# A hybrid recurrence and attention layer pair on one core: the opening rebuilt around feature-major squares, sliced first weights and early products of ones

## The chip, the core and the metric

The kernel runs on one core of a Trainium2 chip. TensorE multiplies matrices, VectorE (DVE in the rows), ScalarE (ACT) and GpSimd (POOL) work elementwise, and SyncE's queue (SPq) issues most transfers. The metric is the device time in microseconds (us) of one execution. Of the kernel before there are three runs, 985.83 to 986.24 us, with a median of 985.9 us.

## The reference, cut to what matters

Two layers are computed for 1024 prompt positions and 8 decode positions, 1032 columns in all, with 1024 features. The first is a gated linear recurrence (HGRN2) of 8 heads, the second a sliding-window attention. The opening of the first layer is this:

```python
def _rmsnorm(x, g):
    xf = x.astype(F32)
    r = lax.rsqrt(jnp.mean(xf * xf, axis=-1, keepdims=True) + NORM_EPS)
    return (xf * r * g.astype(F32)).astype(x.dtype)

def _hgrn2_layer(h, s0, norm_g, w_in, lb, gnorm, w_out):
    B, T, _ = h.shape
    u = _rmsnorm(h, norm_g) @ w_in
    q, f, i, g = jnp.split(u, [HG_KEY_DIM, 2 * HG_KEY_DIM, 2 * HG_KEY_DIM + HG_VAL_DIM], axis=-1)
    q = jax.nn.silu(q.astype(F32)).reshape(B, T, HG_HEADS, HG_HEAD_K)
    ...
    o, s_new = _chunked_gated_recurrence(q, k, v, log_f, s0.astype(F32))
```

## The kernel before, in words

The stream x stands feature-major: eight tiles `A[:, k, :]` of 128 features by 1032 columns. Products are made at fp32 accuracy from two cut parts each. ScalarE writes the high part of a tile of x times the norm's gain (`XH`), VectorE the rest of it (`XL`, line 1285). For a weight block, ScalarE writes the high part (`WH`, line 826) and GpSimd the rest (`WL`, line 682). One block of 128 output features is made in three "units" of 344 columns. A unit has 24 matmuls: for each of the eight k one each of WH with XH, WH with XL, and WL with XH.

The norm's scale per column is applied afterwards, when VectorE takes a unit out of PSUM (`evacuate`, line 1152, times `RB`), so that the products can start before the scale is known. Units are numbered through; block n has the units 3n to 3n+2. Only block 0 is different: its three units advance together, tile by tile of x, as the tiles land. Behind it TensorE runs unit after unit. In turn `it` of the head loop stand nine slots, each with one unit and one piece of recurrence work of the head before.

For the scale, the kernel before loads x a second time, position-major (`xt`, eight tiles of 128 positions by 1024, and `xs` for the decode positions). ScalarE and VectorE square and sum four tiles each (lines 920 and 1292), ScalarE takes Ln and Exp of the 9 columns of sums, and TensorE spreads them over the partitions by nine matmuls with the identity (`spread_scale`, lines 1764 and 1769), ahead of slot 5 of turn 0, which holds unit 5. ScalarE copies the result into `RB`.

Each engine carries out its list in the order in which the program is written, and engines wait for one another by semaphores: `x_hi_act` and `x_lo` count the cut tiles of x, `hi_done` and `lo_pool` the cut weights, `unit_done` finished units, `unit_read` evacuated ones, `rb_done` the scale. A bank of PSUM is taken again for a unit when its earlier unit has been evacuated; this holds from unit 6 on.

In turn 1, slot 0, TensorE runs unit 9 and then `diagonal(0)` (line 1701), which needs the queries that VectorE makes in `first_query(0)` (lines 1208 to 1212). In slot 1 it runs unit 10 and then `level(0, 1)` (line 1716). That one waits for `upd_k`: GpSimd has to make the products of gates (line 702) and update the keys (line 713), behind the rest part of weight block 5 (line 682).

Of the kernel before, what the change touches and what calls it, by code (L numbers as in the profile page):

```python
# [20 lines left out]
D = 1024  # L21
# [112 lines left out]
def build(nc, ctx, ins, outs):  # L134
    fp32, fp32r, bf16, u8 = mybir.dt.float32, mybir.dt.float32r, mybir.dt.bfloat16, mybir.dt.uint8
    ALU, ACT = mybir.AluOpType, mybir.ActivationFunctionType
    AX = mybir.AxisListType
    x_d, w_d, gain_d, lbl_d, st_d, lmask_d, imask_d, ident_d, cs_d, amask_d, smask_d, sink_d, sinks_d, kc_d, vc_d, xt_d, xs_d = ins
    y_d, stp_d, sts_d, kwin_d, vwin_d = outs
# [56 lines left out]
    lb2 = sb("lb2", [P, HEADS, 2], fp32, ra)  # L196
    XT = (K[1], VD, VK, KTT, FP, FG, QU, VH[:].rearrange("p c w -> p (c w)"))
    XS = ST[0:DEC].rearrange("p c w -> p (c w)")
    SUM, RSTD = RAWF[:, 0:NC + 1], RAWF[:, 32:32 + NC + 1]
    SQN, RN = K[0], FG  # L200
# [54 lines left out]
    def sem(name):  # L255
        return ctx.enter_context(nc.semaphore(name))
# [4 lines left out]
    lb_done = sem("lb_done")  # L261
    xt_in = [sem(f"xt_in{c}") for c in range(NC)]
    lbl_in = sem("lbl_in")
    x_hi_act = sem("x_hi_act")
    x_lo = sem("x_lo")
    sq_done = sem("sq_done")
    rstd_done = sem("rstd_done")
    spread = sem("spread")
    rb_done = sem("rb_done")
# [130 lines left out]
    def half(i):  # L400
        return slice(i * 512, (i + 1) * 512)
# [271 lines left out]
    def _(pool):  # L673
# [47 lines left out]

        for n in range(2):
            rest_part(n)
        pool.wait_ge(masks_in, 16 * 3)
# [82 lines left out]
    @block.scalar  # L807
    def _(act):
        nc.scalar.preload_act_table_set("natural_log_exp_and_others")
        link = [0]  # L810
# [106 lines left out]
        act.wait_ge(setup_dve, 1)
        for c in range(NC // 2):
            act.wait_ge(xt_in[c], 16)
            nc.scalar.activation(XT[c][:, 0:D], XT[c][:, 0:D], ACT.Square, accum_out=SUM[:, c:c + 1]).then_inc(sq_done, 1)  # L920
            if c == 2:
                act.wait_ge(setup_dve, 2)
                nc.scalar.activation(lbw[:, 1], lbw[:, 1], ACT.Exp).then_inc(lbl_exp, 1)
        act.wait_ge(xt_in[NC - 1], 32)
        nc.scalar.activation(XS, XS, ACT.Square, accum_out=SUM[0:DEC, NC:NC + 1]).then_inc(sq_done, 1)
        act.wait_ge(sq_done, NC + 1)
        nc.scalar.activation(SUM, SUM, ACT.Ln, scale=1.0 / D, bias=eps[:]).then_inc(sq_done, 1)
        act.wait_ge(sq_done, NC + 2)
        nc.scalar.activation(RSTD, SUM, ACT.Exp, scale=-0.5).then_inc(rstd_done, 1)
# [209 lines left out]
    def _(dve):  # L1139
# [129 lines left out]
        def apply_gate(m):  # L1269
# [32 lines left out]
        nc.vector.tensor_scalar(lb2[:, :, 1], lb2[:, :, 0], -1.0, 1.0, ALU.mult, ALU.add).then_inc(lb_done, 1)  # L1302
        dve.wait_ge(rb_done, 3)
        dve.wait_ge(masks_in, 16 * 3)
        dve.wait_ge(setup_dve, 3)

        for it in range(HEADS + 1):
            r = it - 1
            for slot in range(9):
                j, i = divmod(slot, 3)  # L1310
                if slot == 0 and it:
                    dve.wait_ge(k_done, it)
                if slot == 3 and it:
# [21 lines left out]
                if it == HEADS and slot >= 2:  # L1335
                    apply_norm(slot - 2)
# [301 lines left out]
    def _(pe):  # L1638
# [119 lines left out]

        def spread_scale():

            pe.wait_ge(rstd_done, 1)
            pe.wait_ge(masks_in, 16 * 3)
            for c in range(NC):
                ins = nc.tensor.matmul(R[c // 4][:, (c % 4) * P:(c % 4 + 1) * P], RSTD[:, c:c + 1].broadcast_to([P, P]),
                                       ident[:], start=True, stop=True)
                if c % 4 == 3:
                    ins.then_inc(spread, 1)
            pe.wait_ge(rb_done, 1)
            nc.tensor.matmul(R[0][:, 0:DEC], RSTD[0:DEC, NC:NC + 1].broadcast_to([DEC, P]), ident[0:DEC, 0:DEC],
                             start=True, stop=True).then_inc(spread, 1)  # L1770
# [324 lines left out]
```

## Time and profile before

| | |
|---|---|
| median of three runs | 985.9 us |
| span of the profiled execution | 984.2 us |
| TensorE busy | 962.7 us (98%) |
| VectorE, ScalarE, GpSimd busy | 577.2, 380.9, 406.1 us |
| first product of x, spreading of the scale, first unit behind it | 7.85, 30.37, 32.73 us from the span's start |

The profiled execution is one execution; its span leaves out 1.7 us that the device time of the median run has besides. Times in the rows count from the start of the span. The opening is about the first 58 us of it.

### The profile page before, as it was taken

The page shows a single profiled execution, that of the slowest core. Times are in us where ns is not written, and L with a number is a line of the kernel's source. Part 1 is how long each engine was busy: PE and PEld are TensorE (multiplying, and loading weights), DVE is VectorE, ACT ScalarE, POOL GpSimd, SP SyncE. Part 2 cuts the span into 40 slices and gives each one's busy share as a digit, 9 for nine tenths or more (in the row PEclk, how much of TensorE's full clock was granted, in tenths as well). Part 3 has the DMA queues.
Part 4 walks back from the last instruction along what each step waited for, and adds up shares of the span by engine and source line. Part 5 has one row for each costly group of instructions (what it writes and reads, how often), then busy time and mean ns, then how long its engine had stood idle before and what let it go on. Part 6 is the DMA issues. An engine that isn't in the chain of part 4 may idle for free.

```text
span 984.2 us, 23595 instructions
## 1 busy us (share of the span) xinstructions
PE 962.7 (98%) x9958; PEld 902.2 (92%) x9958; DVE 577.2 (59%) x1195; ACT 380.9 (39%) x766; POOL 406.1 (41%) x295
## 2 busy tenths in 40 slices
PE   6999999999999999999999999999999999999996
PEld 6989999999999999899999999999998888788896
DVE  6455555555464645656942234456667857977635
ACT  7521322231313133424432223442127767866423
POOL 2265455454536363512225541441104534445343
PEclk9999999999999999999999999999999989999999
DMA  9521222223131312332324422321112222332104
GB/s 362 181 66 54 82 69 66 78 58 92 43 111 26 110 45 91 111 110 66 135 80 151 156 88 82 117 66 59 49 43 82 71 65 78 120 101 73 47 30 144
DMA packets 52921, 89.96 MB, mean 91 GB/s; under 512 B 15720, under 2 KB 34760, under 8 KB 52688
## 3 DMA queue, kind: packets, MB, share of 16 engines
q1 hardware_dynamic: 52528, 88.10, 27.9%
q8 instruction: 79, 1.29, 0.5%
q10 hardware_dynamic: 288, 0.35, 0.1%
q14 instruction: 26, 0.21, 0.1%
HBM read 70.80 MB, written 17.64 MB: 90 GB/s over the span
## 4 chain that ended last, share of the span: by engine, by line
PE 92%; DMA 3%; DVE 1%; SPq 1%; ACT 1%; issue 1%; POOL 0%; DVEq 0%; ACTq 0%
PE G L1657 64%; PE G L1954 9%; PE R L1716 3%; PE R L1885 2%; PE R L1899 2%; DMA ST<-xs 2%; PE R L1738 1%; PE R L1727 1%; PE R L1919 1%; PE R L1741 1%; PE R L1929 1%; PE R L1657 1%; PE R L1688 1%; PE R L1747 1%; DMA FG<-head_scales 1%
## 5 line engine op out<-in xcount | busy, mean ns | idle before, releaser
L1657 PE MATMUL G<-XH,WH 128*128 128x344 f32 x1160 | 377.4, 328 | 7.9 <-ACT XH L915 7.9
L1657 PE MATMUL G<-XL,WH 128*128 128x344 f32 x1160 | 370.3, 322 | 1.5 <-DVE XL L1285 0.8
L1657 PE MATMUL G<-XH,WL 128*128 128x344 f32 x744 | 235.6, 320 | 0.0
L1657 PEld LDWEIGHTS G<-XH,WH 128*128 128x128 f32 x1160 | 218.3, 189 | 16.2 <-issue 12.8
L1657 PEld LDWEIGHTS G<-XL,WH 128*128 128x128 f32 x1160 | 218.1, 189 | 4.6 <-issue 3.2
L682 POOL TENSOR_TENSOR WL<-WR,WH 128x1024 fp32r<-128x1024 f32 x40 | 103.3, 2582 | 159.8 <-ACT WH L826 159.8
L1657 PEld LDWEIGHTS G<-XH,WL 128*128 128x128 f32 x744 | 139.7, 188 | 0.0
L1657 PE MATMUL G<-XL,WL 128*128 128x344 f32 x416 | 133.3, 320 | 0.0
L826 ACT ACTIVATE WH<-WR 128x1024 fp32r<-128x1024 f32 x58 | 61.2, 1056 | 182.8 <-PE G L1657 156.7
L713 POOL TENSOR_TENSOR K<-K,FP 128x512 f32<-128x512 f32 x48 | 76.7, 1597 | 91.1 <-PE R L1716 91.1
L759 POOL TENSOR_TENSOR SP<-SP,small 128x1024 f32<-128x1024 f32 (+1 forms) x32 | 57.2, 1787 | 115.1 <-DVE small L1506 115.1
L1657 PEld LDWEIGHTS G<-XL,WL 128*128 128x128 f32 x416 | 78.2, 188 | 0.8 <-issue 0.6
L1054 ACT ACTIVATE SP<-SP,small 128x256 f32<-128x256 f32 (+1 forms) x128 | 61.7, 483 | 32.7 <-DVE small L1495 32.7
L676 POOL TENSOR_TENSOR WR<-WR,gain 128x1024 f32<-128x1024 f32 x18 | 37.5, 2086 | 61.6 <-DMA WR<-w 61.5
L1657 PE MATMUL G<-GR,WH 128*128 128x344 f32 x192 | 61.3, 320 | 0.0
L1657 PE MATMUL G<-GR,WL 128*128 128x344 f32 x192 | 61.3, 319 | 0.0
L1657 PE MATMUL G<-AR,WH 128*128 128x344 f32 x192 | 61.3, 319 | 0.0
L1495 DVE CUSTOM_DVE_ANT_0 SP<-R,amask,sink 128x256 f32<-128x256 f32 (+1 forms) x128 | 52.1, 463 | 3.5 <-PE R L1885 3.0
L1954 PE MATMUL G<-XL,WH 128*128 128x344 f32 x144 | 48.0, 334 | 0.4 <-DVE AR L1614 0.4
L1152 DVE TENSOR_TENSOR RAWQ<-G,RB 128x344 f32<-128x344 f32 x24 | 12.4, 516 | 60.0 <-PE G L1657 60.0
L1954 PE MATMUL G<-XL,WL 128*128 128x344 f32 x144 | 46.1, 320 | 0.0
L1954 PE MATMUL G<-AR,WH 128*128 128x344 f32 x144 | 46.0, 319 | 0.0
(272 smaller groups left out, 1719.2 us busy)
## 6 DMA issues: line engine op xcount, KB each, us to landing
WR<-w SPq DMA_DIRECT2D x58, 512.0 KB, 3.8
A<-x SPq DMA_DIRECT2D x8, 516.0 KB, 7.3
FG<-head_scales SPq DMA_DIRECT2D x8, 516.0 KB, 3.6
RESO<-x SPq DMA_DIRECT2D x8, 516.0 KB, 4.7
h_spill<-H SPq DMA_DIRECT2D x8, 516.0 KB, 2.9
gate_spill<-EV SPq DMA_DIRECT2D x24, 172.0 KB, 2.0
RES<-h_spill SPq DMA_DIRECT2D x24, 172.0 KB, 2.8
SS<-states SPq DMA_DIRECT2D x8, 512.0 KB, 5.4
```

Source lines behind the costliest of these rows:

```text
L676: nc.gpsimd.tensor_tensor(WR[:, n % 3], WR[:, n % 3], gain[:, kind, :].unsqueeze(2).broadcast_to([P, KT, P]), ALU.mult).then_inc(gained, 1)
L682: nc.gpsimd.tensor_tensor(WL[:, n % 3], WR[:, n % 3], WH[:, n % 3].bitcast(fp32), ALU.subtract).then_inc(lo_pool, 1)
L713: nc.gpsimd.tensor_tensor(low, low, decay(l, 1).unsqueeze(2).broadcast_to([P, SEQ // (2 * h), h]), ALU.mult).then_inc(upd_k, 1)
L759: nc.gpsimd.tensor_tensor(sp_, sp_, small[:, q % 2, 4, :].unsqueeze(2).broadcast_to([P, 4, keys.stop - keys.start]), ALU.mult).then_inc(p_ ...
L826: nc.scalar.activation(WH[:, n % 3], WR[:, n % 3], ACT.Copy).then_inc(hi_done, 1)
L1054: nc.scalar.activation(SP_[q % 2][:, i, keys], SP_[q % 2][:, i, keys], ACT.Exp, bias=sm[:, 0, i:i + 1], scale=-1.0, accum_out=sm[:, 2, i:i ...
L1495: ins = nc.vector.tensor_tensor_reduce(out=SP_[q % 2][:, i, keys], in0=ps[:, keys], in1=amask[:, keys], scale=1.0, scalar=sink[:, h + i:h ...
L1657: return nc.tensor.matmul(U[unit_bank(NU * n + i)][:, 0:TU], w[:, n % 3, k, :], x[:, seg(i)], start=(k == 0 and p == 0), stop=(k == KT - 1 ...
L1716: ins = nc.tensor.matmul(b[v * w + shift:v * w + w - h + shift, first // 2:(first + w) // 2].rearrange("p (n h) -> p n h", h=h), K[r % 2][ ...
L1885: ins = nc.tensor.matmul(R[v][u:u + 64, 2 * P * jj + u:2 * P * jj + u + 192], pair(A, q)[rows, jj, u:u + 64], KNEG[rows, tok.start + u:tok ...
L1899: ins = nc.tensor.transpose(R[2 + u][:, cols], SP_[q % 2][rows, i, kb * P:(kb + 1) * P], ident[rows, rows])
L1954: return nc.tensor.matmul(G[unit_bank(u)][:, 0:TU], wt[:, k, :], x, start=(w == 0), stop=(w == 11))
```

## The change

- TensorE first runs 14 matmuls of a tile of ones with itself (`WARM`), whose result is not used, as soon as VectorE has set the ones.
- The first weight block is loaded and cut in two pieces, k 0 to 1 ahead of the first tile of x and k 2 to 7 behind it. The gains are loaded through ScalarE's queue.
- The second, position-major load of x is gone. Squares are made of the feature-major tiles: of k 0 to 2 by GpSimd, between the rest parts of weight blocks 0 and 1, of k 3 to 7 by ScalarE behind the cut of weight block 1. VectorE adds the eight square tiles into one, in seven adds behind its eight cuts `XL`. TensorE sums over the partitions with two matmuls of ones of 512 columns and one of 8. The place, ahead of unit 5, stays.
- ScalarE takes Ln of the three results, then Exp of all 1032 columns, and has `RB` for all partitions.
- `first_query(0)` stands ahead of the evacuation of unit 9, and no more behind it.

```diff
@@ SyncE
-        sp.dma_start(gain[:], gain_d).then_inc(const_in, 16)
-        load_weights(0)
+        sp.dma_start(WR[:, 0, 0:2], w_d[0][:, 0:2]).then_inc(first_in, 16)
         for k in range(KT):
             sp.dma_start(A[:, k, :], x_d[:, k, :]).then_inc(x_in[k], 16)
+            if k == 0:
+                sp.dma_start(WR[:, 0, 2:KT], w_d[0][:, 2:KT]).then_inc(raw_in0, 16)
...
-        for c in range(NC):
-            sp.dma_start(XT[c][:, 0:D], xt_d[:, c]).then_inc(xt_in[c], 16)
-        sp.dma_start(XS, xs_d).then_inc(xt_in[NC - 1], 16)
@@ GpSimd
-        for n in range(2):
-            rest_part(n)
+        rest_part(0)
+        for k in range(SQ_POOL):
+            pool.wait_ge(x_in[k], 16)
+            nc.gpsimd.tensor_tensor(SQX[k][:], A[:, k, :], A[:, k, :], ALU.mult).then_inc(sqx_pool, 1)
+        rest_part(1)
@@ ScalarE
         prepare(1)
...
+        for k in range(SQ_POOL, KT):
+            nc.scalar.activation(SQX[k][:], A[:, k, :], ACT.Square).then_inc(sqx_act, 1)
+            if k == SQ_POOL:
                 act.wait_ge(setup_dve, 2)
                 nc.scalar.activation(lbw[:, 1], lbw[:, 1], ACT.Exp).then_inc(lbl_exp, 1)
...
         prepare(2)
+        act.wait_ge(setup_dve, 1)
+        act.wait_ge(sumx_done, 1)
         for i in range(2):
-            act.wait_ge(spread, i + 1)
-            nc.scalar.activation(RB[:, half(i)], R[i][:], ACT.Copy).then_inc(rb_done, 1)
+            nc.scalar.activation(RB[:, half(i)], R[i][:], ACT.Ln, scale=1.0 / D, bias=eps[:])
+        chained(nc.scalar.activation(RB[:, SEQ:T], G[0][:, SPARE], ACT.Ln, scale=1.0 / D, bias=eps[:]))
+        nc.scalar.activation(RB[:], RB[:], ACT.Exp, scale=-0.5).then_inc(rb_done, 1)
@@ VectorE, behind the eight cuts XL
-        for c in range(NC // 2, NC):
-            dve.wait_ge(xt_in[c], 32 if c == NC - 1 else 16)
-            nc.vector.tensor_tensor_reduce(out=XT[c][:, 0:D], in0=XT[c][:, 0:D], in1=XT[c][:, 0:D], scale=1.0, scalar=0.0,
-                                           op0=ALU.mult, op1=ALU.add, accum_out=SUM[:, c:c + 1]).then_inc(sq_done, 1)
+        for k in range(1, KT):
+            dve.wait_ge(sqx_pool, min(k + 1, SQ_POOL))
+            if k >= SQ_POOL:
+                dve.wait_ge(sqx_act, k + 1 - SQ_POOL)
+            if k > 1:
+                dve.wait_ge(sqx_sum, k - 1)
+            nc.vector.tensor_tensor(SQX[0][:], SQX[0][:], SQX[k][:], ALU.add).then_inc(sqx_sum, 1)
...
+                if slot == 0 and r == 0:
+                    first_query(r)
                 evacuate(9 * it + slot, i, (RAWF, RAWQ, RAWV)[j])
@@ TensorE
+        def input_sums():
+
+            pe.wait_ge(sqx_sum, KT - 1)
+            for i in range(2):
+                nc.tensor.matmul(R[i][:], ones[:], SQX[0][:, half(i)], start=True, stop=True)
+            nc.tensor.matmul(G[0][:, SPARE], ones[:], SQX[0][:, SEQ:T], start=True, stop=True).then_inc(sumx_done, 1)
             pe.wait_ge(masks_in, 16 * 3)
+        pe.wait_ge(ones_set, 1)
+        for _ in range(WARM):
+            nc.tensor.matmul(G[2][:, 0:P], ones[:], ones[:], start=True, stop=True)
```

The change makes two lists of elementwise work longer. On GpSimd, the opening of the list before, from its first weight cut to the keys of head 0, is this; `K_66` is `K[0]`, `K_72` is `K[1]`, and `FP`, `DECC` are products of gates:

```order
L682 TENSOR_TENSOR WL<-WR,WH 128x1024 x6
L702 TENSOR_TENSOR FP<-FG 128x512
L702 TENSOR_TENSOR FP<-FP 128x256
L702 TENSOR_TENSOR FP<-FP 128x128
L702 TENSOR_TENSOR FP<-FP 128x64
L702 TENSOR_TENSOR FP<-FP 128x32
L702 TENSOR_TENSOR FP<-FP 128x16
L702 TENSOR_TENSOR DECC<-FP 128x8
L703 COPY DECC<-FG 128x8
L713 TENSOR_TENSOR K_66<-K_66,FG 128x512
```

In the changed kernel the same place of GpSimd's list reads so; L727 is the squaring of a tile of x:

```order
L684 TENSOR_TENSOR WL<-WR,WH 128x1024
L727 TENSOR_TENSOR K_66<-A 128x1032
L727 TENSOR_TENSOR K_72<-A 128x1032
L727 TENSOR_TENSOR VD<-A 128x1032
L684 TENSOR_TENSOR WL<-WR,WH 128x1024 x5
L704 TENSOR_TENSOR FP<-FG 128x512
```

Three squares have come between the rest parts of weight blocks 0 and 1; nothing else of the list has moved.

On VectorE, the changed kernel has this from the cuts of x to the first evacuation (the rows ahead of it set ones, banks and a constant):

```order
L1287 SCALAR_TENSOR_TENSOR XL<-A,gain,XH 128x1032 x8
L1290 TENSOR_TENSOR lbw<-lbw 128x8
L1298 TENSOR_TENSOR K_66<-K_66,K_72 128x1032
L1298 TENSOR_TENSOR K_66<-K_66,VD 128x1032
L1298 TENSOR_TENSOR K_66<-K_66,VK 128x1032
L1298 TENSOR_TENSOR K_66<-K_66,KTT 128x1032
L1298 TENSOR_TENSOR K_66<-K_66,FP 128x1032
L1298 TENSOR_TENSOR K_66<-K_66,FG 128x1032
L1298 TENSOR_TENSOR K_66<-K_66,RAWV 128x1032
L1299 MEMSET AT 128x1024
```

In the place of the seven adds the kernel before has four squarings with a running sum (line 1292), each over 128x1024 of one tile. The adds are a chain through one tile, and each has two inputs in SBUF.

## Rows read from the trace of the kernel before

**Rows 1.** The page, busy us of an engine, share of the span, instructions.

```profile
PE 962.7 (98%) x9958; PEld 902.2 (92%) x9958; DVE 577.2 (59%) x1195; ACT 380.9 (39%) x766; POOL 406.1 (41%) x295
```

**Rows 2.** Chain that ended last, 0 to 60 us: start us, us, what.

```profile
13.08 15.40 DMA ST<-xs
...
30.37 2.05 PE R L1764 x16
...
32.73 3.98 PE R L1657 x24
36.71 15.11 PE G L1657 x96
51.82 1.50 issue
53.32 0.92 PE R L1701 x60
...
58.22 0.66 PE R L1716 x50
```

**Rows 3.** Timeline of TensorE, block 0: start us, us, what, count.

```profile
7.85 1.20 PE L1657 MATMUL G<-XH,WH 128*128 128x344 f32 x3 [7.85 <-ACT XH L915]
...
10.87 1.06 PE L1657 MATMUL G<-XH,WH 128*128 128x344 f32 x3
...
11.73 1.06 PE L1657 MATMUL G<-XH,WL 128*128 128x344 f32 x3
...
22.49 0.32 PE L1657 MATMUL R<-XH,WH 128*128 128x344 f32 x1
```

**Rows 4.** Timeline of ScalarE, GpSimd and VectorE, 5 to 21 us.

```profile
5.20 1.06 ACT L826 ACTIVATE WH<-WR 128x1024 fp32r<-128x1024 f32 x1 [3.18 <-DMA WR<-w]
6.55 4.94 ACT L915 ACTIVATE XH<-A,gain 128x1032 fp32r<-128x1032 f32 x4 [0.30 <-DMA A<-x]
...
6.33 2.36 POOL L682 TENSOR_TENSOR WL<-WR,WH 128x1024 fp32r<-128x1024 f32 x1 [5.89 <-ACT WH L826]
17.94 2.54 POOL L682 TENSOR_TENSOR WL<-WR,WH 128x1024 fp32r<-128x1024 f32 x1 [9.25 <-ACT WH L826]
...
7.83 1.96 DVE L1285 SCALAR_TENSOR_TENSOR XL<-A,gain,XH 128x1032 fp32r<-128x1032 f32 x1 [4.05 <-ACT XH L915]
...
14.52 3.69 DVE L1285 SCALAR_TENSOR_TENSOR XL<-A,gain,XH 128x1032 fp32r<-128x1032 f32 x3
```

**Rows 5.** Timeline of VectorE and GpSimd at 476 us and at 518 us.

```profile
475.65 1.22 DVE L1271 TENSOR_TENSOR VD<-VD,K 128x1032 f32<-128x1032 f32 x1
476.91 3.31 DVE L1274 TENSOR_TENSOR A<-A,VD 128x1032 f32<-128x1032 f32 x1
...
476.29 2.84 POOL L682 TENSOR_TENSOR WL<-WR,WH 128x1024 fp32r<-128x1024 f32 x1 [7.62 <-ACT WH L826]
...
518.66 1.94 DVE L1402 TENSOR_TENSOR XH<-H,XL 128x1032 fp32r<-128x1032 f32 x1
...
519.47 3.38 POOL L682 TENSOR_TENSOR WL<-WR,WH 128x1024 fp32r<-128x1024 f32 x1
```

**Rows 6.** Groups by line and form: xcount, busy us, mean ns, idle before.

```profile
L747 POOL TENSOR_TENSOR SQA<-SQA,SQ 128x1032 f32<-128x1032 f32 x7 | 16.8, 2405 | 44.4 <-ACT SQ L996 44.4
L996 ACT ACTIVATE SQ<-H 128x1032 f32<-128x1032 f32 x8 | 8.4, 1048 | 0.0
```

**Rows 7.** Timeline of TensorE at 590 us, matmuls of ones.

```profile
590.67 1.90 PE L1846 MATMUL R<-SQA,ones 128*128 128x344 f32 x6
```

**Rows 8.** Timeline of GpSimd, 49 to 58 us.

```profile
49.28 2.40 POOL L682 TENSOR_TENSOR WL<-WR,WH 128x1024 fp32r<-128x1024 f32 x1 [5.98 <-ACT WH L826]
...
56.19 1.53 POOL L713 TENSOR_TENSOR K<-K,FG 128x512 f32<-128x512 f32 x1
```

**Rows 9.** Stretches: us, busy us (count) by engine, PEclk (granted clock), DMA share, GB/s.

```profile
804.00:805.00 1.00, 1.00 (x8) 0.92 (x7) 0.34 (x2) 0.58 (x3) 0.00 (x0) 1.00 0.32 116
806.00:808.00 2.00, 2.00 (x10) 1.85 (x11) 0.00 (x0) 0.00 (x0) 0.96 (x1) 0.50 0.03 8
```

More of the change, by code:

```diff
@@ L53 @@
 GATE_UNITS = NU * HEADS
+SQ_POOL = 3
+WARM = 14
+SPARE = slice(512 - DEC, 512)
 def turn_groups(it):
@@ L137, in build @@
     AX = mybir.AxisListType
-    x_d, w_d, gain_d, lbl_d, st_d, lmask_d, imask_d, ident_d, cs_d, amask_d, smask_d, sink_d, sinks_d, kc_d, vc_d, xt_d, xs_d = ins
+    x_d, w_d, gain_d, lbl_d, st_d, lmask_d, imask_d, ident_d, cs_d, amask_d, smask_d, sink_d, sinks_d, kc_d, vc_d = ins
     y_d, stp_d, sts_d, kwin_d, vwin_d = outs
@@ L196, in build @@
     lb2 = sb("lb2", [P, HEADS, 2], fp32, ra)
-    XT = (K[1], VD, VK, KTT, FP, FG, QU, VH[:].rearrange("p c w -> p (c w)"))
-    XS = ST[0:DEC].rearrange("p c w -> p (c w)")
-    SUM, RSTD = RAWF[:, 0:NC + 1], RAWF[:, 32:32 + NC + 1]
+    SQX = (K[0], K[1], VD, VK, KTT, FP, FG, RAWV)
     SQN, RN = K[0], FG
@@ L261, in build @@
     lb_done = sem("lb_done")
-    xt_in = [sem(f"xt_in{c}") for c in range(NC)]
+    first_in = sem("first_in")
+    first_hi = sem("first_hi")
+    ones_set = sem("ones_set")
+    sqx_pool = sem("sqx_pool")
+    sqx_act = sem("sqx_act")
+    sqx_sum = sem("sqx_sum")
     lbl_in = sem("lbl_in")
@@ L265, in build @@
     x_lo = sem("x_lo")
-    sq_done = sem("sq_done")
-    rstd_done = sem("rstd_done")
-    spread = sem("spread")
+    sumx_done = sem("sumx_done")
     rb_done = sem("rb_done")
@@ L808, in _ @@
     def _(act):
+        act.dma_start(gain[:], gain_d).then_inc(const_in, 16)
         nc.scalar.preload_act_table_set("natural_log_exp_and_others")
@@ L909, in gate_sigmoid @@
             nc.scalar.activation(SG[m % 2][:], GT[m][:], ACT.Sigmoid).then_inc(g_sig, 1)
-        prepare(0)
+        act.wait_ge(first_in, 16)
+        nc.scalar.activation(WH[:, 0, 0:2], WR[:, 0, 0:2], ACT.Copy).then_inc(first_hi, 1)
         act.wait_ge(const_in, 16)
@@ L915, in _ @@
             nc.scalar.activation(XH[:, k, :], A[:, k, :], ACT.Copy, scale=gain[:, GAIN_A, k:k + 1]).then_inc(x_hi_act, 1)
+            if k == 0:
+                act.wait_ge(raw_in0, 16)
+                nc.scalar.activation(WH[:, 0, 2:KT], WR[:, 0, 2:KT], ACT.Copy).then_inc(hi_done, 1)
         prepare(1)
[L917 to L921, printed above, removed]
+        for k in range(SQ_POOL, KT):
+            nc.scalar.activation(SQX[k][:], A[:, k, :], ACT.Square).then_inc(sqx_act, 1)
+            if k == SQ_POOL:
                 act.wait_ge(setup_dve, 2)
                 nc.scalar.activation(lbw[:, 1], lbw[:, 1], ACT.Exp).then_inc(lbl_exp, 1)
[L924 to L929, printed above, removed]
         prepare(2)
+        act.wait_ge(setup_dve, 1)
+        act.wait_ge(sumx_done, 1)
         for i in range(2):
-            act.wait_ge(spread, i + 1)
-            nc.scalar.activation(RB[:, half(i)], R[i][:], ACT.Copy).then_inc(rb_done, 1)
-        act.wait_ge(spread, 3)
-        nc.scalar.activation(RB[:, SEQ:T], R[0][:, 0:DEC], ACT.Copy).then_inc(rb_done, 1)
+            nc.scalar.activation(RB[:, half(i)], R[i][:], ACT.Ln, scale=1.0 / D, bias=eps[:])
+        chained(nc.scalar.activation(RB[:, SEQ:T], G[0][:, SPARE], ACT.Ln, scale=1.0 / D, bias=eps[:]))
+        nc.scalar.activation(RB[:], RB[:], ACT.Exp, scale=-0.5).then_inc(rb_done, 1)
         nc.scalar.preload_act_table_set("sigmoid_and_others")
@@ L1274, in apply_gate @@
             nc.vector.tensor_tensor(A[:, m, :], A[:, m, :], SG[m % 2][:], ALU.mult).then_inc(g_done, 1)
+        nc.vector.memset(ones[:], 1.0).then_inc(ones_set, 1)
         for b in R:
             nc.vector.memset(b[:], 0.0)
-        nc.vector.memset(ones[:], 1.0)
-        nc.vector.memset(SUM, 1.0)
         nc.vector.memset(eps[:], EPS).then_inc(setup_dve, 1)
@@ L1302, in _ @@
         nc.vector.tensor_scalar(lb2[:, :, 1], lb2[:, :, 0], -1.0, 1.0, ALU.mult, ALU.add).then_inc(lb_done, 1)
-        dve.wait_ge(rb_done, 3)
+        dve.wait_ge(rb_done, 1)
         dve.wait_ge(masks_in, 16 * 3)
@@ L1321, in _ @@
                     if slot == 0:
-                        first_query(r)
+                        if r:
+                            first_query(r)
                         for c in range(NC // 2):
@@ L1677, in open_group @@
             else:
-                pe.wait_ge(rb_done, 3)
+                pe.wait_ge(rb_done, 1)
                 pe.wait_ge(unit_read, 2 * NU)
@@ L1757, in head_sums @@
             ins.then_inc(group_done, 1)
-        def spread_scale():
-            pe.wait_ge(rstd_done, 1)
-            pe.wait_ge(masks_in, 16 * 3)
[L1763 to L1770, printed above, removed]
+        def input_sums():
[3 more added lines that the diff above has]
+            nc.tensor.matmul(G[0][:, SPARE], ones[:], SQX[0][:, SEQ:T], start=True, stop=True).then_inc(sumx_done, 1)
+            pe.wait_ge(masks_in, 16 * 3)
+        pe.wait_ge(ones_set, 1)
+        for _ in range(WARM):
+            nc.tensor.matmul(G[2][:, 0:P], ones[:], ones[:], start=True, stop=True)
         pe.wait_ge(setup_dve, 1)
-        pe.wait_ge(hi_done, 1)
+        pe.wait_ge(first_hi, 1)
         for k in range(KT):
             pe.wait_ge(x_hi_act, k + 1)
+            if k == 2:
+                pe.wait_ge(hi_done, 1)
             for i in range(NU):
@@ L1792, in _ @@
                 if it == 0 and slot == 5:
-                    spread_scale()
+                    input_sums()
                 if it or slot >= NU:
@@ L2079 @@
     }
-    arrays["xt"] = v["x_prompt"][0].reshape(NC, P, D).transpose(1, 0, 2)
-    arrays["xs"] = v["x_sample"][:, 0]
     arrays = {k: np.ascontiguousarray(a) for k, a in arrays.items()}
```

## The prediction

> **What bounds the kernel now.** I read the page first. TensorE is busy for 962.7 of the 984.2 us [rows 1], so time can be won or lost almost only where it idles, or runs slowly. The chain of waits from 0 to 60 us shows the three places of the opening. First, the chain runs through the landing of `xs`, from 13.08 to 28.48 us, and then the scale's matmuls start at 30.37 and unit 5 at 32.73 [rows 2]. TensorE itself was hardly late there: units 3 and 4 run from 22.49 [rows 3] and at 24 x 0.157 = 3.77 us each end near 30.03, so the late landing costs next to nothing. Second, at 51.82 there are 1.50 us before `diagonal(0)` [rows 2]: TensorE waits for `first_query(0)`. Third, block 0. Its first product starts at 7.85, and groups of three matmuls then start 0.86 us apart (10.87, 11.73), 0.287 us a matmul [rows 3]. Later 96 matmuls take 15.11 us, 0.157 each [rows 2]. 344 columns in 0.287 us are the 1.2 GHz level and in 0.157 nearly 2.4 GHz. TensorE idles until 7.85, then works block 0 slowly at first. At 0.157 each, the 72 matmuls take 11.3 us. Unit 3 starts at 22.49 [rows 3], so block 0 took 14.6 us, 3.3 more than at the fast level.
>
> The change goes after all three. What it adds stands on VectorE and GpSimd, so I then read their timelines side by side.
>
> **What two rows side by side show.** GpSimd's cut of weight block 0 runs from 6.33 to 8.69. VectorE's first cut starts at 7.83 and takes 1.96 us. Of the later ones three take 3.69 together, 1.2 us from one start to the next [rows 4]. 7.83 + 1.96 is 9.79, which is 1.10 behind the end of GpSimd's instruction. So VectorE's instruction stood still until GpSimd's ended. At 476 us both directions show: GpSimd asks at 476.29 while VectorE's multiply runs to 476.87, and ends at 479.13, 2.26 behind that. VectorE's next multiply was there at 476.91, 0.04 us after the first had ended, and takes 3.31, to 480.22, 1.09 behind GpSimd's end [rows 5]. The one that had been waiting went first, although VectorE had more work directly behind. The other direction stands at 519: VectorE waits from 518.66 and ends at 520.60; GpSimd, whose next instruction comes at 519.47, waits and ends at 522.85, 2.25 after VectorE [rows 5]. So they alternate, at 1.09 + 2.26 = 3.35 us a pair, where both have work with two inputs in SBUF.
>
> The Trainium skill, page "SBUF — State Buffer", section "SBUF: two separate sides", says that a VectorE instruction with two SBUF inputs and a GpSimd instruction that reads SBUF take a shared port pair as an exclusive lock for their whole length. The trace agrees (1.96 us in place of 1.2). It does not say who comes next where both wait; the rows at 476 and 519 do. A reading without the lock is the first rival below, 982.6 us, and the two differ by more than 10 us here.
>
> **The change part by part.**
>
> *Sliced weights.* Before, the first block had landed at about 5.2 and x's first tile at 6.5, about 1.3 us for 512 KB [rows 4]. With a quarter of the block ahead, the first tile lands at about 5.3 (bounds 5.0 to 5.6). XH of it takes 1.2 (four in 4.94 [rows 4]) and is ready at 6.5, and XL of it (behind, from 6.5) runs to 7.75, its full length, since GpSimd waits for the second slice: landed at 6.4, cut by 7.3 (three quarters of 1.06 [rows 4]).
>
> *VectorE's cuts against GpSimd.* This is the main term. GpSimd now has five long instructions while VectorE cuts: rest part 0, three squares, rest part 1. A square of 1032 columns with two reads is nearest to line 747, 2.41 us alone [rows 6], 2.26 when it had been waiting. GpSimd asks at 7.36 and gets its turn at 7.75. From then it always has the next one ready, and so does VectorE, since tiles of x land every 1.3 us and a pair takes 3.35. XL 1 to XL 5 each come behind one GpSimd instruction: 7.75 + 5 x 3.35 = 24.5. XL 6 and XL 7 follow freely, 2 x 1.2: 26.9. Before, XL 7 ended at 18.2 [rows 4]. Behind XL 7, TensorE has six matmuls of block 0 left, 0.94 us: block 0 ends at 27.9, not 22.49. Its faster clock is lost in waits for XL.
>
> *The adds.* After XL 7 VectorE does a tiny instruction (27.1), then seven adds of 1032 columns in a chain. Two dependent ones at 476 stand 1.26 apart [rows 5]; 7 x 1.26 = 8.8. The inputs of ScalarE are hidden: it stops after its first square until the tiny VectorE instruction, then four more at 1.05 [rows 6] end at 31.5, always ahead of the add that wants them. Behind them it cuts weight block 2 (32.5). That calls GpSimd's rest part 2 in among the adds, 2.1 more on one add. The sum is there at 27.1 + 8.8 + 2.1 = 38.0. TensorE, with units 3 and 4 behind block 0, comes at 27.9 + 7.54 = 35.4 and waits 2.6 us.
>
> *The sums.* Four passes of 512 columns at 0.29 x 512/344 = 0.43, and two tiny ones: 2.0 us. Before it was 32.73 - 30.37 = 2.36 [rows 2]. Unit 5 starts at 38.05 + 2.0 = 40.05, in place of 32.73 (32.7): **+7.4 us**.
>
> *Ln and Exp.* They are two passes over 1032 columns, about 2.1 to 2.5 us. Unit 6 needs the first evacuation, 3.8 us after the sums; 2.5 + 0.5 fits. Unit 5 is the cover; without it, up to 3.0. Before, this was a copy, so ScalarE's gates for head 0 come about 2.3 us later against TensorE, but they are wanted only at slot 7, 11 us on. Taken at 0.
>
> *Missing transfers.* 4 MB less lands before the masks and weight block 2. Nobody waited for these for long, and now nobody does.
>
> *First query.* It takes away 1.50 us at 51.82 [rows 2]. What is late next: TensorE would reach `level(0, 1)` 1.5 us earlier, at 56.7 in old time, but GpSimd's keys end at 56.19 + 1.53 = 57.72 [rows 8], and GpSimd's chain hangs on the cut of block 5 and so on the end of unit 8, which the query does not move. Of the 1.5 us 0.5 is left (58.22 to 57.72). And the three query instructions now run when GpSimd cuts block 5 at 49.28 [rows 8]: one of them goes first, and another comes between that cut and the products, while the products themselves get freer. I take 0.3 gained (bounds -0.3 to 1.5).
>
> **Sum.** +7.4 - 0.3 = +7.1 us on the span of 984.2, 991.3 us. The median of the runs is 985.9, so 993.0 us.
>
> **Rivals.** *Side by side.* If squares did not shut out VectorE, block 0 would start at 6.5, wait for WL 0 at 9.7, and run its other 63 matmuls in 9.9, to 19.6; WL 1 is there at 20.1; units 3 and 4 to 27.65, the adds by 26.9, sums to 29.65. That is 3.0 less than 32.7, with the query 3.3: 982.6 us. For it speaks that the squares read one tile only; against it all of rows 4 and 5. 0.10.
>
> *VectorE always first.* Then XL runs almost freely to about 18.5, GpSimd's squares stand behind it, and rest part 1 comes at 27 to 29. TensorE waits for WL 1 at the start of unit 3, and units 3 and 4 with the sums end at 36.7 to 38.7: +4 to +6, 990 to 992 us. In any order 8 cuts, 7 adds and 5 or 6 long GpSimd instructions must not overlap: 8.8 + 8.4 + 11.3 + 2.3 = 30.8 us from 6.5 on. 0.13, and its time lies in my range.
>
> *The clock falls back.* TensorE now works 1.4 us in each 3.35 and waits 2.6 us before the sums. At 806 us the granted clock fell from 1.00 to 0.50, the 1.2 GHz level, in a stretch of tiny matmuls of 16 columns, with TensorE counted busy [rows 9]. In block 0 the slow level costs nothing by itself: nine matmuls at 0.287 are 2.6, below 3.35. Behind block 0 the 2.6 us of waiting absorb it. If it falls at the wait, unit 5 and part of the next run slowly, 2 to 4 us more: 995 to 997. The same page of the profile has 1.50 us of waiting at 51.82 without a fall. 0.12.
>
> *Cover found.* If the exclusion costs only part (handovers that skip a square, x later than I think), 987.9 to 990 us: 0.08. No net change: 0.03.
>
> **How the numbers follow.** The forecast, 990.5 to 995, has 0.54; both slow rivals 0.25; partial cost 0.08; no change 0.03; faster 0.10. A measurement here tells about 0.2% from nothing, 2 us. Slower 0.87, same 0.03, faster 0.10. For 8 in 10 the range goes from 989 to 997: below it lie the first rival and most of the partial case, above it the worst of the clock.
>
> **What would show it.** In the changed trace: XL 1 to XL 5 at 2.5 to 3.4 us each and 3.35 apart; XL 7 ending near 27; the adds' end near 38; a wait of TensorE before the sums; unit 5 near 40; the first wait on keys about 1 us long at `level(0, 1)`. It would be wrong if XL stays at 1.2 apart, or if the adds end before 30.

## The result, and the profile after

The changed kernel takes 992.6 us in the median of six runs (990.96 to 995.26), and the kernel before 986.1 in six runs beside it: a ratio of 1.0068, with an interval of 1.0056 to 1.0081. It is slower by 6.6 us. The forecast was 993.0 us in a range of 989 to 997.

The profiled execution took 990.96 us, the shortest of the six, with a span of 989.1 against 984.2 before. The page, busy us of each engine, with [rows 1] as the row before:

```profile
PE 966.8 (98%) x9974; PEld 903.9 (91%) x9974; DVE 591.5 (60%) x1193; ACT 380.9 (39%) x761; POOL 415.7 (42%) x298
```

The shares say nothing: TensorE is at 98% in both. The chain of waits of the changed kernel, 0 to 66 us, says where the time went. It answers to [rows 2]:

```profile
2.12 5.57 DMA A<-x
...
8.90 7.79 DVE XL L1287 x4
16.69 2.68 issue
19.37 5.81 DVE XL L1287 x3
...
26.51 1.25 DVE K L1298
...
30.61 3.31 DVE K L1298
...
36.70 1.98 PE R L1771 x4
...
38.81 3.88 PE R L1665 x24
...
62.60 1.00 issue
63.61 0.72 PE R L1724 x48
```

From 8.9 to 36.7 us the chain now is VectorE's: its cuts `XL`, then the adds (line 1298; `K` is the memory that holds the square tiles). The 2.68 us marked "issue" are a cut too: VectorE's timeline has the fifth `XL` there and no idle time. Unit 5 starts at 38.81, where it started at 32.73: 6.1 us later. `level(0, 1)` starts at 63.61 against 58.22, 5.4 later: 0.7 came back in between, where the first query is. Behind that point the kernel before has 984.2 - 58.2 = 926.0 us left and the changed one 989.1 - 63.6 = 925.5. The whole loss lies in the opening.

VectorE from 10 to 31 us in the changed kernel, which answers to [rows 4]:

```profile
10.80 2.93 DVE L1287 SCALAR_TENSOR_TENSOR XL<-A,gain,XH 128x1032 fp32r<-128x1032 f32 x1
...
19.37 3.40 DVE L1287 SCALAR_TENSOR_TENSOR XL<-A,gain,XH 128x1032 fp32r<-128x1032 f32 x1
22.70 2.49 DVE L1287 SCALAR_TENSOR_TENSOR XL<-A,gain,XH 128x1032 fp32r<-128x1032 f32 x2
...
30.61 3.30 DVE L1298 TENSOR_TENSOR K<-K,FP 128x1032 f32<-128x1032 f32 x1
```

And GpSimd in the same stretch (line 684 the rest parts of the weights, line 727 the squares):

```profile
7.06 2.72 POOL L684 TENSOR_TENSOR WL<-WR,WH 128x1024 fp32r<-128x1024 f32 x1 [6.62 <-ACT WH L925]
9.75 5.75 POOL L727 TENSOR_TENSOR K<-A 128x1032 f32<-128x1032 f32 x2
15.46 2.89 POOL L727 TENSOR_TENSOR VD<-A 128x1032 f32<-128x1032 f32 x1
18.32 3.36 POOL L684 TENSOR_TENSOR WL<-WR,WH 128x1024 fp32r<-128x1024 f32 x1
...
30.42 2.40 POOL L684 TENSOR_TENSOR WL<-WR,WH 128x1024 fp32r<-128x1024 f32 x1 [8.74 <-ACT WH L832]
```

Read the two side by side. A cut of 1.2 us takes 2.93 while GpSimd squares and 3.40 while it cuts weights. The starts of the two engines' instructions follow each other at the same distance, 2.86 us: neither engine shows idle time, and each does one instruction while the other stands. Two cuts behind the last of GpSimd's instructions take 2.49 together. The fifth add (3.30) stands behind the rest part at 30.42.

TensorE follows `XL`, tile by tile. Its timeline in the changed kernel, block 0, against [rows 3]:

```profile
6.28 0.71 PE L1665 MATMUL G<-XH,WH 128*128 128x344 f32 x3 [0.24 <-ACT XH L922]
...
11.51 0.64 PE L1665 MATMUL G<-XH,WH 128*128 128x344 f32 x3
...
13.79 0.74 PE L1665 MATMUL G<-XL,WH 128*128 128x344 f32 x3 [1.17 <-DVE XL L1287]
```

The first product comes at 6.28 (7.85 before). Three matmuls behind others take 0.64 us as printed, where it was 1.06: block 0 runs at the fast level from its first product. It gains nothing, because three groups of three (1.5 us) come only every 2.86 us. The waits of the changed kernel, 0 to 65 us (us in total, times, longest), say so in two lines:

```profile
PE G L1665 <- DVE XL L1287: 6.1, 6, 1.6
...
PEld R L1771 <- DVE K L1298: 2.6, 1, 2.6
```

### The profile page after: what moved, and what is told of

Same layout as the page of the kernel before. It is cut to its first block, busy times and chain, and to the rows that moved or that the text cites. A ratio compares the mean times of both kernels' runs of the same rounds, so it can differ in the third digit from the quotient of the medians.

```text
span 989.1 us, 23620 instructions
## 1 busy us (share of the span) xinstructions
PE 966.8 (98%) x9974; PEld 903.9 (91%) x9974; DVE 591.5 (60%) x1193; ACT 380.9 (39%) x761; POOL 415.7 (42%) x298
## 3 DMA queue, kind: packets, MB, share of 16 engines
HBM read 66.57 MB, written 17.64 MB: 85 GB/s over the span
## 4 chain that ended last, share of the span: by engine, by line
PE 92%; DVE 4%; DMA 2%; ACT 1%; issue 1%; POOL 0%; SPq 0%; DVEq 0%; ACTq 0%
PE G L1665 63%; PE G L1962 9%; PE R L1724 3%; PE R L1893 2%; PE R L1907 2%; PE R L1746 1%; PE R L1735 1%; DVE XL L1287 1%; PE R L1927 1%; PE R L1749 1%; PE R L1937 1%; PE R L1665 1%; DVE K L1298 1%; PE R L1696 1%; PE R L1755 1%
```

## The experiments

Ratios are against the kernel before on the same chip, with 95% intervals. "Unit 5" and "level" are the starts of unit 5 and of `level(0, 1)` in the profiled execution. TensorE has the same list from one to the other in all kernels, so the distance tells the query's part.

| kernel | median us | ratio | unit 5 | level |
|---|---|---|---|---|
| before | 986.1 | | 32.73 | 58.22 |
| after | 992.62 | 1.0068 [1.0056, 1.0081] | 38.81 | 63.61 |
| first query alone, on the kernel before | 985.78 | 1.0002 [0.9991, 1.0013] | 32.48 | 57.39 |
| all squares on ScalarE | 987.86 | 1.0023 [1.0011, 1.0035] | 34.02 | 58.85 |
| no products of ones | 991.72 | 1.0064 [1.0049, 1.0078] | 40.56 | 65.38 |
| rest part 1 ahead of the squares | 994.45 | 1.0092 [1.0076, 1.0108] | 41.46 | 66.57 |
| no adds | 989.47 | 1.0038 [1.0024, 1.0051] | 36.72 | 61.55 |
| squares on ScalarE, rest part 2 behind the adds | 985.39 | 1.0000 [0.9991, 1.0009] | 32.01 | 56.84 |
| the same without products of ones | 984.78 | 0.9985 [0.9975, 0.9994] | 31.78 | 56.59 |
| the same with weight block 0 in one piece | 984.19 | 0.9983 [0.9974, 0.9993] | 31.21 | 56.00 |
| the same with rest part 1 on VectorE | 984.22 | 0.9986 [0.9977, 0.9994] | 31.69 | 56.52 |
| the last, no products of ones, an earlier square | 983.76 | 0.9978 [0.9969, 0.9987] | 31.23 | 56.06 |

"The same" is the kernel with the squares on ScalarE and rest part 2 behind the adds.

**1. The first query alone**, on the kernel before:

```diff
+                if slot == 0 and r == 0:
+                    first_query(r)
                 ...
-                        first_query(r)
+                        if r:
+                            first_query(r)
```

> The kernel before with one part of the change: first_query(0) stands ahead of the evacuation of unit 9. Theory (GpSimd's keys are late next): the wait of 1.50 us ahead of diagonal(0) is gone, a new one of about 1.0 us stands ahead of level(0, 1), 0.2 to 0.6 us are gained: 985.5 to 985.9 us. Rival (all of the wait is won): 984.6 us, and no wait ahead of level(0, 1).

Measured: 1.0002. In the trace `diagonal(0)` starts at 51.56 without a wait, and a wait of 1.03 us stands instead ahead of `level(0, 1)`, at 56.36. From unit 5 to the level it is 24.91 us, where it was 25.49: 0.6 gained. GpSimd ended its last key at 55.78 + 1.51 = 57.29, and the level starts at 57.39. So keys are late next, as said. A gain of 0.6 us can't be told from none in the total.

**2. All squares on ScalarE**, so that GpSimd has only the rest parts. This takes away the collision of squares and cuts, and leaves the adds:

```diff
-SQ_POOL = 3
+SQ_POOL = 0
 ...
-            if k == SQ_POOL:
+            if k == 3:
 ...
-            dve.wait_ge(sqx_pool, min(k + 1, SQ_POOL))
-            if k >= SQ_POOL:
-                dve.wait_ge(sqx_act, k + 1 - SQ_POOL)
+            dve.wait_ge(sqx_act, k + 1)
```

> The changed kernel with all eight squares on ScalarE, none on GpSimd; the small Exp stays behind the fourth square. Theory (GpSimd's squares take turns with VectorE's cuts): XL 2 to XL 7 stand 1.2 to 1.3 us apart, XL 7 ends near 17.9 in place of 25.2, rest part 1 holds VectorE to 20.2, seven adds of 1.37 and rest part 2 among them end near 32; unit 5 starts near 34 in place of 38.8, so some 4.7 us less than the changed kernel: 987 to 988.5 us. Rival (the loss is the chain of adds, or TensorE's clock, and the squares are innocent): within 1 us of the changed kernel, 992 to 993 us.

The chain of this kernel:

```profile
9.06 9.34 DVE XL L1287 x7
...
31.91 1.98 PE R L1769 x4
...
34.02 3.89 PE R L1663 x24
```

Seven cuts in 9.34 us, from 9.06 to 18.40, where the changed kernel needed from 8.90 to 25.18. The cuts end 6.8 us earlier. The tiny instruction behind them (line 1290) then stands behind rest part 1 and takes 2.38 us in place of 0.15, so the last add ends 4.8 us earlier. Of the loss of 6.1 us ahead of unit 5, 4.8 were the three squares on GpSimd. The median falls by 4.8 us too, by the ratios 4.4. TensorE idled for 3.4 us ahead of the sums here, and they still took 2.1 us at a granted clock of 1.00.

**3. No products of ones** (`WARM = 0`):

> The changed kernel without the 14 products of ones. Theory (block 0 is bound by VectorE's cuts, so TensorE's rate there is worth nothing): matmuls of block 0 at the slow level for the first k, XL 7 and the sums where they were, 992 to 993.5 us as the changed kernel. Rival (the products pay for themselves anyway): 2 to 3.5 us more, 995 to 996.

The median is 991.7, no worse than with them. Block 0 begins slowly in this kernel; its `XL` still ended at 25.24 and its last add at 36.72, the times of the changed kernel. So the products of ones bought nothing here. But the profiled execution, at 994.57 us the slowest of the six, brought something that only the rival had: it starts unit 5 at 40.56. Its windows around the sums (us, busy us and count of each engine, granted clock, DMA share, GB/s):

```profile
34.00:36.90 2.90, 0.61 (x4) 0.32 (x4) 2.50 (x3) 0.00 (x0) 0.00 (x0) 1.00 0.47 172
37.00:40.30 3.30, 3.30 (x6) 1.24 (x5) 1.35 (x5) 0.00 (x0) 0.00 (x0) 0.50 0.00 0
40.50:44.00 3.50, 3.50 (x24) 3.50 (x24) 0.79 (x2) 3.29 (x5) 0.00 (x0) 1.00 0.00 0
```

TensorE idled for 2.3 us, then the granted clock stood at 0.50, the 1.2 GHz level, for the sums: they took 3.8 us in place of 2.1. Then it was back. The same stretch of the changed kernel's profiled execution:

```profile
36.70:38.80 2.10, 2.10 (x7) 1.14 (x8) 1.48 (x5) 0.00 (x0) 0.00 (x0) 1.00 0.00 0
```

After the same wait there was no fall here. It costs 1.7 us where it happens (3.8 less 2.1).

**4. Rest part 1 ahead of the squares**, on GpSimd. It asks whether another order in the same queue loses less:

```diff
+        rest_part(1)
         for k in range(SQ_POOL):
             ...
-        rest_part(1)
```

> The changed kernel with GpSimd's rest part 1 ahead of its three squares. Theory (what must not overlap adds up, in whatever order): XL 7 ends near 18 and block 0 near 20, 7 us earlier, but the squares now stand between the adds and the last add ends at 36 to 38 as in the changed kernel, so TensorE only waits longer ahead of the sums: 992 to 995 us, the upper end if the clock falls in a wait of 8 us. Rival (only the delay of block 0 counts): unit 5 near 32, 985 to 986 us.

It is the slowest of all. GpSimd's timeline:

```profile
18.02 2.53 POOL L684 TENSOR_TENSOR WL<-WR,WH 128x1024 fp32r<-128x1024 f32 x1 [8.04 <-ACT WH L832]
20.52 3.77 POOL L728 TENSOR_TENSOR K<-A 128x1032 f32<-128x1032 f32 x2
```

And VectorE's first add:

```profile
24.39 2.85 DVE L1298 TENSOR_TENSOR K<-K,K 128x1032 f32<-128x1032 f32 x1 [3.81 <-POOL K L728]
```

`XL` ran freely and ended at 18.30. GpSimd meanwhile stood idle for 8.0 us: rest part 1 waits for ScalarE's cut of weight block 1, and the squares, whose tiles of x had long landed, stood behind it in the list. Then they had GpSimd to themselves, 1.9 us each; this is the duration alone that the trace before did not have. VectorE idled for 3.8 us until the first two were there, and its first two adds collided with the third square and with rest part 2. The last add ended at 37.41, 0.8 later than in the changed kernel. TensorE had been done long before and waited 9.0 us. The granted clock of this kernel:

```profile
32.00:36.00 4.00, 0.00 (x0) 0.00 (x0) 3.67 (x3) 0.00 (x0) 0.00 (x0) 0.50 0.12 47
36.00:41.00 5.00, 3.55 (x4) 1.51 (x5) 2.74 (x7) 0.00 (x0) 0.00 (x0) 0.50 0.00 0
```

The sums took 4.0 us at 1.2 GHz, 1.9 more. The time came as expected, but not by the reason given alone: both engines had idle time here, so this is not only the sum of what must not overlap. The order loses by GpSimd's wait for ScalarE, by the collisions that are left (3.6 us on two adds), and by the clock in the long wait. What the squares would cost VectorE without that wait, this run does not show.

**5. No adds.** The scale comes from the squares of k 0 alone; TensorE still waits for all of them. It prices the adds:

```diff
-        for k in range(1, KT):
-            ...
-            nc.vector.tensor_tensor(SQX[0][:], SQX[0][:], SQX[k][:], ALU.add).then_inc(sqx_sum, 1)
 ...
-            pe.wait_ge(sqx_sum, KT - 1)
+            pe.wait_ge(sqx_pool, SQ_POOL)
+            pe.wait_ge(sqx_act, KT - SQ_POOL)
```

> The changed kernel without the seven adds: the scale is made of the squares of k 0 alone, the other squares are made and not used. Theory (of the 6.1 us by which unit 5 is late, XL 7 and block 0 explain some 3.7, the adds the rest): TensorE comes to the sums at 34.3 and does not wait, unit 5 starts near 36.4, 2.4 us before the changed kernel, and its clock does not fall there: 989 to 990.5 us. Rival (the adds explain all of it): near 986.

The chain of this kernel goes through TensorE's own work behind the cuts:

```profile
9.39 13.87 DVE XL L1287 x5
...
23.30 4.04 PE G L1658 x24
...
36.72 3.89 PE R L1658 x24
```

Unit 5 at 36.72, 2.1 earlier, though its cuts ended at 25.65, 0.5 later than in the changed kernel, since x landed later. The median falls by 3.2 us. Most of the 11.5 us from the first add to the last were covered by the end of block 0 and by units 3 and 4; what they cost is TensorE's wait of 2.3 us. With them gone 4.0 us of loss stay, and these are the late cuts.

**6. Rest part 2 behind the adds**, with all squares on ScalarE:

```diff
         rest_part(1)
+        pool.wait_ge(sqx_sum, KT - 1)
         pool.wait_ge(masks_in, 16 * 3)
         for it in range(HEADS + 1):
```

> The kernel with all squares on ScalarE, and GpSimd's rest part of weight block 2 behind VectorE's last add. Theory (each long GpSimd instruction between VectorE's costs its length): the adds end near 30.0 in place of 31.9, unit 5 starts near 32.1; with 0.6 us from the first query some 1.2 us below the kernel before in the trace: 984 to 985.5 us. Rival (TensorE's wait for the adds is not what counts): as the kernel with all squares on ScalarE, 987.9.

Unit 5 at 32.0, 2.0 us earlier than in experiment 2 and 0.7 earlier than before; the total is level with the kernel before, 1.0000. In this profiled execution the first add waited for ScalarE's second square until 20.26, though VectorE was free at 18.4.

**7. The same without products of ones** (`WARM = 0`). Here no wait for `XL` covers a slow block 0, so it is the fair trial of them:

> The same without the products of ones. Here block 0 is no more held by VectorE, so TensorE's rate counts. Theory: block 0 runs at the slow level at first and ends near 23, 3 us later; the wait ahead of the sums takes up 1.7 of that, unit 5 starts about 0.7 to 1.5 us later: 985 to 986.5 us. Rival (the clock in block 0 is worth nothing anywhere): no difference to the kernel with them.

My theory fell. No loss: 984.78 us, 0.6 less than with them, and unit 5 at 31.78, 0.2 earlier. The rival holds. TensorE's timeline of this kernel, and then of the one with products of ones (experiment 6), each to the first matmul of unit 3:

```profile
10.96 1.13 PE L1664 MATMUL G<-XL,WH 128*128 128x344 f32 x3
11.94 0.63 PE L1664 MATMUL G<-XH,WH 128*128 128x344 f32 x3
...
20.92 0.32 PE L1664 MATMUL R<-XH,WH 128*128 128x344 f32 x1
```

```profile
7.80 0.74 PE L1664 MATMUL G<-XL,WH 128*128 128x344 f32 x3 [0.61 <-DVE XL L1288]
9.35 0.74 PE L1664 MATMUL G<-XH,WH 128*128 128x344 f32 x3 [0.81 <-ACT XH L923]
...
11.12 0.74 PE L1664 MATMUL G<-XL,WH 128*128 128x344 f32 x3 [0.35 <-DVE XL L1288]
11.69 0.63 PE L1664 MATMUL G<-XH,WH 128*128 128x344 f32 x3
...
20.79 0.43 PE L1664 MATMUL R<-XH,WH 128*128 128x344 f32 x1
```

Without them five groups of three run slowly, from 6.32 on. At 0.86 in place of 0.47 us [rows 3] that is 1.95 us more. With them the same five groups wait for cut tiles of x, 0.61, 0.81 and 0.35: 1.77 us. From 11.9 on both run alike, and unit 3 starts 0.13 us apart. I had expected a slow block 0 to be three microseconds longer; here the slow level ends after the first five groups (in experiment 10 after about seven), and their tiles come hardly faster than it works.

**8. The same with weight block 0 in one piece** (`load_weights(0)` and `prepare(0)` as before the change, and TensorE waits for `hi_done`):

> The kernel of e5_rest2_behind_adds with the first weight block loaded and cut in one piece ahead of x, as in the kernel before. Theory (block 0 is held by the landing of x, by VectorE's cuts and by rest part 1): GpSimd's rest part 0 is done by 8.7 in place of 10, XL 0 waits for it and ends near 9.8 in place of 7.7, XL 7 ends near 18.2 as with slices; unit 5 within 0.3 us of 32.0: 985 to 985.8 us. Rival (the slices are worth what they bring the first product forward): unit 5 1.3 us later.

984.19 us, below what the theory had (985 to 985.8), and unit 5 at 31.21, 0.8 earlier than in experiment 6, where the theory had it level within 0.3 and the rival 1.3 later. Neither came. The first cut of x waits for GpSimd again, but everything behind it ran earlier: ScalarE's last cut of x ended at 16.05 and VectorE's at 17.58, against 17.03 and 18.36 in experiment 6. In the kernels with slices that last cut of ScalarE's ended between 16.62 and 17.22. So the slices bring nothing. Whether they delay x, or x only landed early in this execution, is not shown: the intervals of the two ratios just overlap. The kernel of experiment 10 without slices was not tried.

**9. The same with rest part 1 on VectorE**, behind its cuts:

```diff
@@ GpSimd
-        rest_part(1)
         ...
@@ VectorE, behind the eight cuts XL
+        dve.wait_ge(hi_done, 2)
+        nc.vector.tensor_tensor(WL[:, 1], WR[:, 1], WH[:, 1].bitcast(fp32), ALU.subtract).then_inc(lo_one, 1)
```

> The kernel of e5_rest2_behind_adds, with the rest part of weight block 1 made by VectorE behind its eight cuts (about 1.2 us) in place of GpSimd (2.36 us, in which VectorE stands still). Theory: the adds start near 19.8 and end near 29.1, 0.9 us earlier; unit 5 near 31.2: 983 to 984.5 us. Rival (no shared wait there): as e5_rest2_behind_adds or later by 1.2 us.

It gave 0.3 us in the trace, not 0.9: VectorE was done at 19.9, and the first add again waited for ScalarE's second square, to 20.27. The medians are 1.2 us apart, more than the trace explains; the single runs of either kernel spread over 3 us.

**10. The best version**: experiment 9 without products of ones, and with ScalarE's first square ahead of its cut of weight block 1, so that the second is there in time:

```diff
-WARM = 14
+WARM = 0
 ...
-        prepare(1)
         for k in range(SQ_POOL, KT):
             ...
+            if k == 0:
+                prepare(1)
```

> The kernel of e9_rest1_dve without the products of ones, and with ScalarE's first square ahead of its cut of weight block 1. Theory: the adds, which there start at 20.27 behind ScalarE's second square, start near 19.9, unit 5 near 31.3 in place of 32.73 before: with the first query 2 us below the kernel before, 983 to 984 us. Rival (what is won there lands in a wait for weight block 1): 984.5 or more.

Measured: 983.76 us, 0.22% faster than the kernel before. Its chain has left VectorE:

```profile
8.95 12.68 PE G L1669 x66
21.63 7.53 PE R L1669 x48
29.17 1.94 PE R L1775 x4
...
31.23 3.89 PE R L1669 x24
```

Its last add starts at 27.84 and takes 1.23, so the sums find it ready at 29.17, by only 0.1 us: the two engines are level here. The total can't be told from experiments 8 and 9 (984.19 and 984.22). From 8.95 to 55.03 us, where the wait for keys begins, the trace shows no wait of TensorE's at all. It is 1.5 us earlier at unit 5 than the kernel before, and 2.2 at the level.

## Why the prediction was right

The total is 992.6 where 993.0 was forecast. The mechanism is as forecast, term by term below, but that the total hits within 0.4 us is luck. In the profiled execution the span grew by 4.9 us, where +7.1 was forecast: unit 5 was 1.3 us less late, the query gave 0.4 more, and 0.5 more came back behind the opening. The median of the runs lies 1.7 us above the profiled execution, which no term of the forecast has.

- **The exclusion, strictly in turn.** Right. `XL` 1 to 5 came behind one GpSimd instruction each: `XL` 1 behind the end of rest part 0 (1.9 us), `XL` 2 to 4 behind a square (2.86 us each), `XL` 5 behind rest part 1 (3.33 us). Experiment 2 shows that the squares are the cause: without them the seven cuts take 9.3 us in place of 16.3. The Trainium skill, page "SBUF — State Buffer", section "SBUF: two separate sides", gives the exclusive lock, and the runs agree (2.93 us in place of 1.2); that the two then alternate is what the rows here add. The rival side by side is refuted. So is the cover found: no handover skipped a square, and x was not late.
- **A square's price, over-sized.** I took 2.26 us in turn from line 747, an addition that reads two tiles. A square is a multiply that reads one tile twice, and takes 1.9 us alone (experiment 4); in turn it is 2.86 - 1.09 = 1.77. Three times 0.49 is 1.5 us: `XL` 7 ended at 25.2, not 26.9, with 0.2 from an earlier start.
- **The adds, under-sized.** They stand 1.37 us apart, not 1.26: 1.23 of duration and 0.13 to the next start. Without the collision the seven take 9.4 us, not 8.8. The second multiply of the pair in [rows 5] waits for a semaphore of the first too (line 1272), and yet stands only 0.04 behind its end; so the semaphore alone does not explain the 0.13, and its cause stays open. The collision with rest part 2 cost 2.06, against the 2.1 forecast. End at 36.65, forecast 38.0.
- **The sums.** 36.70 to 38.81, 2.1 against 2.0. Unit 5 at 38.81, forecast 40.05: +6.1, forecast +7.4.
- **Ln and Exp, slices, missing transfers at 0.** No run shows a cost. In the changed kernel VectorE waits 3.1 us for the scale, but TensorE works on through it without a wait; experiment 8 has the slices at nothing, or at a small loss.
- **Products of ones at 0.** Right in the total, and in the changed kernel for the reason given. But the bound on their worth, 3.3 us if block 0 hangs on TensorE's rate, was much too high: experiment 7 has no late cuts, and without them unit 3 starts 0.1 us later and unit 5 no later, since the slow groups fill the waits for the first tiles.
- **The query.** 0.7 gained in the changed kernel and 0.6 alone, forecast 0.3. Keys were late next and the new wait is 1.00 us, as forecast. Counted from the start of unit 5, GpSimd's first key update (line 713) ended after 25.0 us before, 24.8 in experiment 1 and 24.7 in the changed kernel: the rest part of weight block 5 grew from 2.4 us to 2.8, and the products of gates shrank from 4.2 to 3.6 and 3.7.
- **The clock falls back.** Not in the profiled execution of the changed kernel, but it is real: experiments 3 and 4 show it at this place, for 1.7 and 1.9 us. The six runs of the changed kernel lie between 990.96 and 995.26, and its two slowest, 993.8 and 995.3, have the lowest mean granted clock, 0.991 against 0.994 to 0.996. By the profile alone the change costs 4.9 us, by the medians 6.6. Falls of the clock may have made those two runs slow, but no trace of them exists, and they do not explain the median: the two runs it lies between, 992.2 and 993.1, have 0.996 and 0.995, no less than the profiled execution's 0.994, and are 1.2 and 2.1 us longer. Where these 1.7 us lie is open.
- **VectorE always first, 990 to 992.** The changed kernel's own trace refutes it: `XL` 2 to 4 stand 2.86 us apart. Its sum of all that must not overlap, 30.8 us from 6.5 on, still came near: the last add ended at 36.65. Experiment 4 let `XL` run free by another order, but it is no test of this rival: GpSimd idled for 8.0 us in it, and unit 5 at 41.46 has 1.9 us of slow sums.

The expected gain of this rebuild went into VectorE: it takes the second load of x away, which nobody waited for by more than a few tenths, puts seven adds on the engine that TensorE was following tile by tile, and three squares on GpSimd that collide with its cuts.

## What to carry to other kernels

Before you move work from one elementwise engine to GpSimd, set VectorE's timeline beside it. Where both had two-input work in SBUF, they went strictly in turn here, so count the sum of both lists and not the longer one; ScalarE's squares ran beside either for nothing. Price a term by a row with the same operation and the same inputs, and a chain of dependent instructions by more than one pair. Before you put an instruction ahead of others in a queue, see what it waits for: whatever stands behind it waits too. Before you speed up a start, see what the next thing in line is: here a fast TensorE met a tile that was not there.

## What the runs showed of the hardware

- A GpSimd multiply that reads one tile twice takes 1.905 us for 1032 columns, and an addition that reads two tiles 2.405 [rows 6]. The operation is hardly the reason: over 344 columns, with two tiles, a multiply takes 0.910 us (line 809 of the changed kernel) and an addition 0.925 (line 804). The group of the square in experiment 4 (busy us, mean ns), and then the same instructions in turn with VectorE's cuts in the changed kernel:

```profile
L728 POOL TENSOR_TENSOR K<-A 128x1032 f32<-128x1032 f32 x2 | 3.8, 1905 | 0.0
```

```profile
L727 POOL TENSOR_TENSOR K<-A 128x1032 f32<-128x1032 f32 x2 | 5.7, 2893 | 0.0
```

- The granted clock can differ after the same wait. After 2.3 us of idling it stood at 1.00 in the changed kernel and at 0.50 in experiment 3. After 3.4 us, in experiment 2, it was still at 1.00. In experiment 4 TensorE idled from 28.4 us on; the clock was at 1.00 until 31.4 and at 0.50 from 32.4 to the end of the wait.
- The stretch at 0.50 near 806 us [rows 9] is not equally long in every execution, though TensorE's work there is the same. The granted clock put it at 6.8 us in the kernels before and after, 3.4 in experiment 10 and 10.2 in experiment 3. Behind the start of `level(0, 1)` these had 926.0 and 925.5, 924.9 and 927.3 us left. Over all twelve profiled executions it goes the same way: with 3.4 us at 0.50 there are 924.9 and 925.1 us left (experiments 10 and 5), with 6.8 from 925.2 to 926.1 (seven executions), with 10.2 from 927.3 to 928.7 (experiments 1, 3 and 6). This is a spread of 3.8 us between executions of kernels that differ only in the opening, and makes it plain why a gain of 0.6 us is hard to see in a median. The rows of experiment 10, and then of experiment 3 with its first and last:

```profile
804.00:806.00 2.00, 2.00 (x12) 1.67 (x13) 0.00 (x0) 0.00 (x0) 1.47 (x1) 0.79 0.00 0
806.00:808.00 2.00, 2.00 (x18) 1.04 (x16) 0.42 (x1) 0.00 (x0) 0.00 (x0) 0.50 0.03 8
808.00:810.00 2.00, 2.00 (x32) 1.57 (x29) 1.12 (x4) 0.97 (x2) 0.35 (x1) 0.85 0.25 66
```

```profile
810.00:812.00 2.00, 2.00 (x14) 1.83 (x13) 0.53 (x2) 1.99 (x9) 0.09 (x1) 0.95 0.73 257
...
822.00:824.00 2.00, 2.00 (x15) 1.79 (x14) 1.42 (x6) 1.62 (x7) 0.00 (x0) 0.99 0.17 61
```

A mean of 0.79 over 2 us is 0.84 us at 0.50: 0.84 + 2 + 0.60 is 3.4. In experiment 3 the five rows left out are all at 0.50: 0.2 + 10 + 0.04 is 10.2.
